# Another assignment of PSUM bank pairs to the last gate, key and value tiles in a two-layer encoder step

## What was changed

Gate 3 goes to pair 0, the key to pair 1 and the value to pair 0; TensorE's and ScalarE's waits, and the bank that ScalarE's copies and VectorE's rotary step read, follow. Gate 3's wait for the copy of gate 2 moves ahead of the tile; the value's copy is waited for by the first product of the first combined pair (bank 4) instead of the second (bank 6), and the key's rotary step by the second instead of the first. On ScalarE the four first part copies all come ahead of the key's swap, and the part copy 4, the wait for the key's rotary sum and the two gate loads come ahead of the value's copy. After the combined pairs TensorE waits for `c21_taken` (the copy out of bank 5) ahead of both halves of the first query tile instead of ahead of its second half.

```diff
--- before.py
+++ after.py
@@ -1001,19 +1001,19 @@
                 all_heads(pe, l, head)
                 last_head_end(l)
 
-                feature_tile(1, nth(l, AT_EARLY, gate_chunk(3)[1]), xt_hi, xt_lo, 1,
+                pe.wait_ge(gate_copied, 7 * l + 3)
+                feature_tile(1, nth(l, AT_EARLY, gate_chunk(3)[1]), xt_hi, xt_lo, 0,
                              between={(0, 3): lambda: output_transposes(l, HEADS - 1, 2)})
 
-                pe.wait_ge(gate_copied, 7 * l + 3)
-                feature_tile(0, nth(l, AT_EARLY, 2), xt_hi, xt_lo, 0)
+                feature_tile(0, nth(l, AT_EARLY, 2), xt_hi, xt_lo, 1)
                 pe.wait_ge(gate_copied, 7 * l + 4)
-                feature_tile(1, nth(l, AT_EARLY, 2), xt_hi, xt_lo, 1)
+                feature_tile(1, nth(l, AT_EARLY, 2), xt_hi, xt_lo, 0)
 
                 def split_a(k):
                     pe.wait_ge(a_lo_ready, l * KT + k)
 
-                first_waits = {0: lambda: (split_a(KH), rope_pair_free(l * ROPES + 2 * HEADS + 1)),
-                               1: lambda: pe.wait_ge(swa_v_copied, l + 1),
+                first_waits = {0: lambda: (split_a(KH), pe.wait_ge(swa_v_copied, l + 1)),
+                               1: lambda: rope_pair_free(l * ROPES + 2 * HEADS + 1),
                                KH: lambda: split_a(KT)}
                 for u in range(FF_PAIRS):
                     combined_pair(*pair_at(l, BRANCH, u), sums_before(l, 1) if u == 0 else None,
@@ -1021,6 +1021,7 @@
 
                 q = pair_at(l, BRANCH, FF_PAIRS)[0]
                 pe.wait_ge(c11_taken, q)
+                pe.wait_ge(c21_taken, q)
 
                 def value_transposes():
                     pe.wait_ge(swa_v_copied, l + 1)
@@ -1032,8 +1033,6 @@
                 for j in range(2):
                     for half in range(2):
                         rope_half_free(l * ROPES + (2 * HEADS + 1) + j, half)
-                        if half:
-                            pe.wait_ge(c21_taken, pair_at(l, BRANCH, FF_PAIRS)[0])
                         feature_tile(j, nth(l, AT_SWA, 1), xt_hi, xt_lo, 0, half)
                     if j == 0:
                         value_transposes()
@@ -1269,7 +1268,7 @@
                 act.wait_ge(rope_added, l * ROPES + 2 * HEADS)
                 if f == 2:
                     act.wait_ge(gate_stored, 16 * (8 * l + FF_PAIRS + 2))
-                fn(halves(gate_of[f % 2][:]), pair(1 if f == 3 else 0), ACT.Copy).then_inc(gate_copied, 1)
+                fn(halves(gate_of[f % 2][:]), pair(0), ACT.Copy).then_inc(gate_copied, 1)
 
             def store_gate(l, f):
                 act.wait_ge(gate_copied, 7 * l + f + 1)
@@ -1367,18 +1366,17 @@
                 act.wait_ge(unit_pv, 3 * HEADS * (l + 1))
                 act.wait_ge(dec_ms_ready, HEADS * (l + 1))
                 act.wait_ge(o_ms_ready, HEADS * (l + 1))
-                part_highs(l, BRANCH, 0, (0, 1))
+                part_highs(l, BRANCH, 0, (0, 1, 2, 3))
                 act.wait_ge(gate_stored, 16 * 8 * (l + 1))
-                swap(l, l * ROPES + 2 * HEADS, 0, nth(l, AT_EARLY, 2), 1.0)
-                part_highs(l, BRANCH, 0, (2, 3))
+                swap(l, l * ROPES + 2 * HEADS, 0, nth(l, AT_EARLY, 2), 1.0, 1)
                 ta_high(l, 4)
-                act.wait_ge(chunk_done[1], nth(l, AT_EARLY, 2) + 1)
-                act.wait_ge(dec_pv, 2 * HEADS * (l + 1))
-                fn(halves(sv_t[:]), pair(1), ACT.Copy).then_inc(swa_v_copied, 1)
+                part_highs(l, BRANCH, 0, (4,))
                 act.wait_ge(rope_added, l * ROPES + 2 * HEADS + 1)
                 load_gate(gate_of[0][:], l, 0, 0)
                 load_gate(gate_of[1][:], l, 0, 1)
-                part_highs(l, BRANCH, 0, (4,))
+                act.wait_ge(chunk_done[1], nth(l, AT_EARLY, 2) + 1)
+                act.wait_ge(dec_pv, 2 * HEADS * (l + 1))
+                fn(halves(sv_t[:]), pair(0), ACT.Copy).then_inc(swa_v_copied, 1)
                 part_highs(l, BRANCH, 0, (5, 6))
                 act.wait_ge(swa_v_copied, l + 1)
                 for dst, src in ((swk_out, sk_t), (swv_out, sv_t)):
@@ -1578,7 +1576,9 @@
                 if i < 2:
                     act.wait_ge(up_done, 3 * q + 1 + 2 * i)
                     if u == 0 and part == BRANCH:
-                        act.wait_ge(swa_v_copied, l + 1)
+                        act.wait_ge(rope_swapped, 2 * (l * ROPES + 2 * HEADS + 1))
+                        act.wait_ge(rope_cos_done, 2 * (l * ROPES + 2 * HEADS + 1))
+                        act.wait_ge(o_n_ready, HEADS * (l + 1))
                     elif u == 0 and part:
                         act.wait_ge(row_evacuated[3 + i], l * GROUPS + 4 + 2 * part)
                     elif u == 0 and i == 0:
@@ -1593,7 +1593,7 @@
                     if u == 0 and part == 0:
                         act.wait_ge(row_evacuated[4], l * GROUPS + 2)
                     if u == 0 and part == BRANCH:
-                        act.wait_ge(rope_cos_done, 2 * (l * ROPES + 2 * HEADS + 1))
+                        act.wait_ge(swa_v_copied, l + 1)
                     if q:
                         act.wait_ge(c21_taken, q)
                 src, dst = ((X1, X2), (X2, X3), (X2, X5))[i]
@@ -2625,7 +2625,7 @@
                 part_low(l, BRANCH, 0, 1)
                 dve.wait_ge(gate_stored, 16 * 8 * (l + 1))
                 rotate(l, l * ROPES + 2 * HEADS, 0, nth(l, AT_EARLY, 2), 1.0,
-                       [(sk_t[:], slice(0, P), lambda t: t[:])])
+                       [(sk_t[:], slice(0, P), lambda t: t[:])], which=1)
                 for o in (2, 3):
                     part_low(l, BRANCH, 0, o)
                 weight_sums(l, BRANCH, 0, 4)
```

## The computation

```python
def project_in(x, w, pos):
    B, T, _ = x.shape
    h = x @ w
    qd, kd, vd, qs, ks, vs, ga, gb = jnp.split(h, SPLIT_POINTS, axis=-1)
...
    ks = rope(ks.reshape(B, T, N_SWA_KV_HEADS, SWA_HEAD_DIM), pos)
    vs = vs.reshape(B, T, N_SWA_KV_HEADS, SWA_HEAD_DIM)
    return qd, kd, vd, qs, ks, vs, jax.nn.sigmoid(ga), jax.nn.sigmoid(gb)

def finish_layer(x, a, b, ga, gb, w_a, w_b, w_o, g1, b1, w_up, w_down, g2, b2):
    mix = (ga * (a @ w_a) + gb * (b @ w_b)) @ w_o
    x = layer_norm(ALPHA * x + mix, g1, b1)
    h = jnp.square(jax.nn.relu(x @ w_up)) @ w_down
    return layer_norm(ALPHA * x + h, g2, b2)
```

## Baseline

| what | value |
| --- | --- |
| time, median of 3 runs | 2187.18 us (2185.69 to 2187.75) |
| profiled execution, its own time | 2187.18 us |
| its span in the trace | 2185.4 us |
| TensorE matmul (PE) busy | 2175.2 us (100%) |
| TensorE weight load (PEld) busy | 1981.7 us (91%) |
| VectorE (DVE) busy | 1408.0 us (64%) |
| ScalarE (ACT) busy | 1135.6 us (52%) |
| chain that ended last, share of PE | 99% |
| mean granted TensorE clock | 0.999 of full speed |

### Its profile

One profiled execution on the slowest core, in us unless ns is written; L12 is line 12 of the kernel. 1 busy time (PEld: TensorE's weight loads), 2 busy tenths in 40 slices (PEclk: granted clock), 3 DMA queues, 4 the chain that ended last, 5 costly groups with the idle time before them and its releaser, 6 DMA issues.

```text
span 2185.4 us, 38374 instructions
## 1 busy us (share of the span) xinstructions
PE 2175.2 (100%) x15290; PEld 1981.7 (91%) x15290; DVE 1408.0 (64%) x2324; ACT 1135.6 (52%) x2401; POOL 0.2 (0%) x4
## 2 busy tenths in 40 slices
PE   9999999999999999999999999999999999999998
PEld 8988889999989898989889888899999898989897
DVE  6757777776466573736667577786764665736466
ACT  4457776686323262626234677666853232626261
POOL 0000000000000000000000000000000000000000
PEclk9999999999999999999999999999999999999999
DMA  5366552431431222222233765525214312222231
GB/s 186 102 243 253 200 214 101 151 111 50 147 119 39 87 78 83 86 74 88 106 108 103 275 233 191 206 86 172 74 51 148 116 54 79 85 73 88 68 111 73
DMA packets 68160, 268.18 MB, mean 123 GB/s; under 512 B 10984, under 2 KB 12648, under 8 KB 61296
## 3 DMA queue, kind: packets, MB, share of 16 engines
q1 hardware_dynamic: 43136, 152.75, 20.5%
q10 hardware_dynamic: 24848, 112.99, 14.5%
HBM read 236.35 MB, written 25.95 MB: 120 GB/s over the span
## 4 chain that ended last, share of the span: by engine, by line
PE 99%; DVE 0%; DMA 0%; DVEq 0%; issue 0%; ACT 0%; ACTq 0%
PE PS L549 11%; PE PS L551 11%; PE PS L550 11%; PE PS L642 10%; PE PS L644 10%; PE PS L643 10%; PE PS L575 8%; PE PS L577 8%; PE PS L576 8%; PE PS L768 2%; PE PS L793 2%; PE PS L732 1%; PE PS L683 1%; PE PS L898 1%; PE PS L782 1%; PE PS L714 1%
## 5 line engine op out<-in xcount | busy, mean ns | idle before, releaser
L549 PE MATMUL PS<-xt_hi,w_hi 128*128 128x320 f32 x1312 | 420.7, 321 | 0.0
L551 PE MATMUL PS<-xt_hi,w_lo 128*128 128x320 f32 x1312 | 405.3, 309 | 0.0
L550 PE MATMUL PS<-xt_lo,w_hi 128*128 128x320 f32 x1312 | 405.1, 309 | 0.0
L1128 ACT ACTIVATE w_hi<-w_raw 128x1024 fp32r<-128x1024 f32 x194 | 203.6, 1058 | 361.8 <-PE PS L644 286.0
L1914 DVE TENSOR_TENSOR w_lo<-w_raw,w_hi 128x1024 fp32r<-128x1024 f32 x194 | 235.4, 1222 | 235.9 <-ACT w_hi L1128 232.3
L642 PE MATMUL PS<-w_hi,act_a_hi 128*128 128x512 f32 x800 | 312.2, 390 | 0.0
L644 PE MATMUL PS<-w_hi,act_a_lo 128*128 128x512 f32 x800 | 311.4, 389 | 0.0
L643 PE MATMUL PS<-w_lo,act_a_hi 128*128 128x512 f32 x800 | 311.4, 389 | 0.0
L549 PEld LDWEIGHTS PS<-xt_hi,w_hi 128*128 128x128 f32 x1312 | 246.6, 188 | 10.6 <-issue 8.0
L550 PEld LDWEIGHTS PS<-xt_lo,w_hi 128*128 128x128 f32 x1312 | 246.9, 188 | 0.1
L551 PEld LDWEIGHTS PS<-xt_hi,w_lo 128*128 128x128 f32 x1312 | 246.3, 188 | 0.0
(11 more groups left out here) (282 smaller groups left out, 4574.0 us busy)
## 6 DMA issues: line engine op xcount, KB each, us to landing
w_raw<-in_weights SPq DMA_DIRECT2D x274, 512.0 KB, 3.5
kc<-in_k_cache ACTq DMA_DIRECT2D x32, 1024.0 KB, 7.7
vc<-in_v_cache ACTq DMA_DIRECT2D x16, 2048.0 KB, 8.8
gates_kept<-a_t ACTq DMA_DIRECT2D x8, 640.0 KB, 7.0
k_out<-k_t ACTq DMA_DIRECT2D x16, 320.0 KB, 2.4
v_out<-rows ACTq DMA_DIRECT2D x2, 2560.0 KB, 16.9
mix_a<-a_t ACTq DMA_DIRECT2D x2, 2560.0 KB, 11.7
rope_c<-gates_kept ACTq DMA_DIRECT2D x10, 320.0 KB, 3.2
```

The costliest lines, as they stand in the source:

```text
L549: mm(out, wh, hi[:, k, c], start=(k == 0), stop=False)
L550: mm(out, wh, lo[:, k, c], start=False, stop=False)
L551: last = mm(out, wl, hi[:, k, c], start=False, stop=(k == KT - 1))
L1128: fn(w_hi[slot][:], raw[:, j, :], ACT.Copy).then_inc(w_hi_made[s], 1)
```

## Forecast, written ahead of the run

TensorE sets the time where the change acts, so its new waits add: 2.1 + 1.7 + 0.8 = 4.6 us per layer, 9.2 us for two; 2187.2 + 9.2 = 2196.4 us, range 2192.5 to 2200.0.

## Timing with the edit

New time over old: 1.0056, so slower.

The changed kernel takes 2198.79 us (2198.28 to 2199.62, median of 4 runs) beside 2186.43 us for the kernel before (2185.69 to 2187.75): slower by 12.4 us, a ratio of 1.0056 with a 95% interval of 1.0039 to 1.0074. The profiled execution took 2201.14 us, with a span of 2199.4 us, 14.0 us more than the span before.

A forecast was written before the change was run, and what follows sets the result against it.

The forecast's parts named there:

- That nothing would give the time back: Behind the seams, VectorE and ScalarE don't make up TensorE's stalls; otherwise time stays near 2187.5 us (0.07 for the same).
- First seam: Gate tile 2 to 3: tile 3 waits for ScalarE's copy of tile 2 behind a weight split; 2.1 us a layer.
- Second seam: Value tile to first branch product: product waits for the value's copy out of bank 4; 1 to 2.4, say 1.7 us.
- The slip: Key's rotary sum before the value's copy on ScalarE slips 2 us more than TensorE, from two more weight splits.
- Third seam: After the last branch product: the key tile waits for the whole of c21; 0.8 us a layer.
- The latest sum that the prediction gave: Whole kernel, if the copies at the second seam come at their latest: 2198 us.

## Looking back

### Why the prediction was right in direction and in range, and short in its sum

The forecast was 9.2 us more (2196.4 us, range up to 2200.0); measured were 12.4 us more (2198.79 us).

**Main cause.** TensorE was without a pause in this part of the kernel, and the change made it wait in three places of each layer for ScalarE to empty a PSUM bank. It now starts gate 3 1.96 us late, the first product of the first combined pair (the first branch product) 2.48 us late and the first query tile 0.73 us late. Over two layers that is 10.3 us of the 12.4 us by which the kernel became slower. With ScalarE's old order put back and only the banks and TensorE's waits left as changed, the kernel still took 9.6 us more than before (2196.31 beside 2186.75 us), 7.5 us of it in pauses by its trace. So the larger part is the assignment of the banks and the waits that go with it: a tile in the pair that was filled just before it can't start until that pair has been copied out. Of that part the third wait, which holds back the first half of a query tile for a bank that this half doesn't write, is some 0.8 us a layer, measured with this wait as the only change. The order on ScalarE is the smaller part, about 2.8 us.

**That nothing would give the time back** was right in the main. With the third wait as the only change, the trace lost some 0.8 us in each layer at that seam and did not regain it. Behind the longer pauses the lag grew from seam to seam; only 0.2 us of it was given back in each layer, behind the second one.

**First seam, gate 2 to gate 3, forecast 2.1 us:** 1.96 us lost. The step was read off directly: the weight split of 1.06 us, the copy of 0.69 us and the signals between. With the copy put ahead of the split the pause shrank from 2.11 to 1.11 us between starts, which shows that the split lay in it.

**Second seam, value tile to the first branch product, forecast 1 to 2.4 us and counted as 1.7:** 2.48 us. This is the step whose size failed. The chain had been named rightly: the value's copy stands behind the key's sum and two DMA issues in ScalarE's program, and the sum slips because two more part copies (weight splits) come ahead of the key's swap. The slip was estimated at 2 us more than TensorE's own delay. It measured 4.4 - 2.4 = 2.0 us: the sum ended at 386.36 us instead of 381.97, while TensorE came 2.4 us later. With that slip the estimate already led to the late end of its range, and taking the middle of it had no ground. With ScalarE's old order back the pause was 1.20 us between starts instead of 2.63. With the value's copy alone moved ahead it was 1.20 us as well, but 0.97 us appeared before the fifth product of the first combined pair, since VectorE was still late from the key's swap. A late step on a helper engine is paid at the next place where TensorE needs that engine.

**Third seam, the last branch product to the first query tile, forecast 0.8 us:** 0.73 us lost. The prediction calls the tile the key tile; it is the first query tile.

**Left out: the clock.** The prediction put the price of a pause at its length. In the trace of the changed kernel TensorE ran at 0.50 to 0.51 of its clock for some 3 us behind the second pause of each layer (1.2 instead of 2.4 GHz), matmuls starting 0.27 us apart instead of 0.15, and this cost about 1.5 us each time. In the kernel before, the records show 1.00 in the same place. The Trainium skill, "TensorE: Matmul & The Clock Gate", Part 1 under "What's actually happening", describes two levels, 1.2 and 2.4 GHz, set by how busy the PE has been recently. The trace agrees: the fall stands behind a pause, and the values are near 0.5 and 1.0. It did not come every time. With gate 2's copy moved ahead of the split, two pauses of 2.6 us passed with the clock at 1.00. In the kernel before with only ScalarE's late value copy added, and the first branch product waiting for it, a pause of 3.50 us was followed by half clock in layer 0 and by 1.00 in layer 1. Over the five traces that have pauses of 2.1 us or more, those of the changed kernel and of four variants, there are twelve such pauses and five falls. So pauses make up 10.3 us, and the rest of the 12.4 us fits one or two falls in an execution. The mean granted clock of the timed runs points the same way: it is 0.998 in all four of the changed kernel and 0.999 in every later run of the kernel before, and the traces without a fall behind a pause show 0.999, while 0.998 stands only in traces with one or two. How many falls each timed run had stays open.

The latest sum that the prediction gave was 2198 us. That 2198.79 us still lies in the range is owed to its margin: no term in it stood for the clock.

### What to carry to other kernels

Where TensorE has no gap, price a new wait by the last step of the engine that empties the buffer: everything that stands ahead of that step in its program order, its own waits included, is in the price. Give neighbouring tiles different banks, so that each copy has a whole tile's time to finish. When a copy by a helper engine is ordered behind something late, follow that lateness to the next use as well, since curing one wait may only move it.

### What the runs showed of the hardware that was not expected

A pause of TensorE of 2.1 to 3.5 us costs more than its length in some cases: behind five of twelve the granted clock was half for 3 to 6 us, 1.5 to 2.8 us lost. Behind the pauses of 1.2 us or less at these seams it stayed at 1.00 in every trace. A pause of 3.50 us was followed by a fall in one layer and not in the other. The pause of 2.1 us ahead of gate 3 in layer 0 was followed by a fall with the value's copy moved ahead and with ScalarE's old order back, but not in the changed kernel, though the three programs are the same up to that pause. So neither the length of a pause nor its place in the program decides, and the fall can differ from one execution to the next; what decides it was not tested.
